# Streaming encoder step on eight cores: input slices in buffers of their own, loaded in pairs, and eleven empty matmuls ahead of slice 0's far columns

## The chip, the cores and the metric

The kernel runs on the eight cores of one Trainium2 chip, two dies of four cores. Each core runs the same program on its own data; nothing is exchanged between them. The metric is device time in microseconds of the slowest core.

## What is computed

The reference is one step of a one-layer encoder with two attention groups. Cut to what this change touches:

```
h = x * rsqrt(mean(x*x) + eps) * g_pre
[qA|kA|vA|zA|qB|kB|vB|zB] = h @ w_in          # x: 1024 prompt tokens + 16 per sample, D_MODEL 1024
oA = sliding-window attention with sinks;  oB = differential attention over all tokens
mix = concat(oA*silu(zA), oB*silu(zB)) @ w_out
x = x + RMSNorm(mix);  x = x + sigmoid(x @ w_gate) * RMSNorm(p @ w_ple)
```

Each core owns 128 prompt tokens and 16 sample tokens, and computes keys and values of all 1024 + 16 tokens (columns, TOK = 1040) for attention group B.

## The kernel before

**Layout.** The input comes feature-major: eight slices k of 128 features (partitions) by 1040 token columns, float32, 532 kB each. Columns 0 to 271 are the near ones (NEAR: the neighbour's and the own tile and the samples), 272 to 1039 the far ones. Weights come in blocks of 128 output columns (128 x 1024 floats, 512 KB) into six slots `w_raw`; `BLOCKS` gives their order, k0 and v0 (head 0 of keys and values) first.

**Products of full precision by three passes.** For k and v blocks a product is the sum of three matmuls, hi x hi, hi x lo, lo x hi (L517 to L519; L520 to L522 behind the change). The high parts are rounded copies: ACT makes `x_hi` (times the gain; L1033, L1036, L931) and `w_hi` (L923, L927), and DVE makes the low parts, `x_lo` (L1220) and `w_lo` (L1356, L1365; v0's first part is POOL's, L1172). TensorE can take slice k when both parts of it are there.

**The opening.** TensorE first runs twelve empty matmuls on a zeroed tile (L814), then k0 and v0 on slice 0's near columns, whose data come first; then, for k = 0 to 7, it waits for `x_hi_done` and `x_lo_done` of slice k and does k0 and v0 on it (slice 0: the far columns only). Features 2 to 7 of each weight block (`HEAD` = 2) are loaded apart, as k0's and v0's rest. Then come the column sums of squares (L565), which wait for `added`: ACT squares each slice (L935) into two buffers in turn, DVE adds them up (L1231, L1234), POOL does one of the adds (L1181, slice 4). Then four query blocks (L543), and so on through the layer.

**Orders.** Each engine runs its own program in the order written; semaphores tie them together. ACT's order is: slice 1's high part, k0's rest, slice 2's, v0's rest, square 0, then slice k's high part and the square of k - 2 in turn. DVE's is the low parts and adds likewise. SP issues all loads, in one queue: `load_x(k)` and `load_part` (heads and rests). Slices 0 and 1 lie in `x_first` (in the place of `v_tok`), 2 in `k_near`, 3 in `prob`, 4 and 5 in `early`; with NX = 6 buffers, slices 6 and 7 go into the buffers of 0 and 1, and SP waits ahead of each until DVE, ACT and POOL are done with what lay there. Behind them SP issues the four query blocks, small tables and the strip.

Of the kernel before, what the change touches and what calls it, by code (L numbers as in the profile page):

```python
# [16 lines left out]
F32 = mybir.dt.float32  # L17
F32R = mybir.dt.float32r
BF16 = mybir.dt.bfloat16
ALU = mybir.AluOpType  # L20
ACT = mybir.ActivationFunctionType
# [3 lines left out]
P = 128  # L25
D = 1024
KT = D // P
# [18 lines left out]
TOK = SEQ + DSEQ  # L46
NEAR = 2 * P + DSEQ
NOWN = P + DSEQ
OWN = slice(P, NEAR)
# [3 lines left out]

TILES = [0, P] + [NEAR + t * P for t in range(NT - 2)]
Y_PARTS = [slice(0, 2), slice(2, 4), slice(4, 6), slice(6, 7), slice(7, 8)]
PIECES = ((True, 0, 0, 256), (False, 0, 256, 256), (False, 256, 512, 512))
# [131 lines left out]
def encoder_step(nc, xT, pT, w_in, w_out, w_gate, w_ple, gains, lam_in, sinks_a, sinks_s, consts, strip, band,  # L188
                 sample_b, sample_a, pick, is_map, kb_cache, vb_cache, ka_cache, va_cache,
                 yT, kT_out, vT_out, rolled_k, rolled_v):  # L190
    with ExitStack() as ctx:
        mk = Maker(nc, ctx)
# [3 lines left out]
        x_hi, x_lo = mk.sb("x_hi", [P, KT, TOK], F32R), mk.sb("x_lo", [P, KT, TOK], F32R)  # L196
# [29 lines left out]


        k_near_flat = mk.sb("k_near", [P, BH * NEAR])
        k_far = [mk.sb(f"k_far{s}", [P, TOK - NEAR]) for s in range(2)]
        k_near = k_near_flat[:].rearrange("p (h c) -> p h c", h=BH)  # L230
        v_tok_at = -(-nc.sbuf_base // 32) * 32
        v_tok = mk.sb("v_tok", [P, NT, BH * P])
        x_first = nc.alloc_sbuf_tensor_at("x_first", [P, 2, TOK], F32, offset=v_tok_at)
        vT = mk.sb("vT", [P, TOK])
# [47 lines left out]

        x_raw = [x_first[:, 0, :], x_first[:, 1, :], k_near_flat[:, 0:TOK], prob[:, 0:TOK], early[:, 3 * TOK:4 * TOK], early[:, 4 * TOK:5 * TOK]]
        NX = len(x_raw)

# [15 lines left out]
        gain_in, consts_in, small_in, strip_in = mk.sem("gain_in"), mk.sem("consts_in"), mk.sem("small_in"), mk.sem("strip_in")  # L301
        x_in = [mk.sem(f"x_in{s}") for s in range(NX)]
        block_in = [mk.sem(f"block_in{s}") for s in range(SLOTS)]
# [50 lines left out]
        def wait_released(eng, b):  # L354

            if b in SPLIT:
                eng.wait_ge(w_lo_done, SPLIT[b] + 1)
            elif b in GATES_FIRST:
                eng.wait_ge(first_gates, GATES_FIRST.index(b) + 1)
            else:  # L360
                eng.wait_ge(block_used, pe_blocks.index(b) + 1)
# [70 lines left out]
        def _(sp):  # L432
# [9 lines left out]
            def load_x(k):  # L442
                if k >= NX:
                    sp.wait_ge(x_lo_done, k - NX + 1)
                    sp.wait_ge(squared, k - NX + 1)
                    sp.wait_ge(x_g_done, k - NX + 1)
                sp.dma_start(x_raw[k % NX], xT[:, k, :]).then_inc(x_in[k % NX], 16)

# [8 lines left out]
            sp.dma_start(x_raw[0][:, FAR], xT[:, 0, FAR]).then_inc(x_in[0], 16)  # L457
            load_x(1)
            load_part("k0", slice(HEAD, KT), block_in[slot_of("k0")])
            load_x(2)  # L460
            load_part("v0", slice(HEAD, KT), block_in[slot_of("v0")])
            for k in range(3, NX):
                load_x(k)
            sp.dma_start(consts_sb[:], consts).then_inc(consts_in, 16)
            for k in range(NX, KT):
                load_x(k)
            for i in range(2, SLOTS):
# [46 lines left out]
        def _(pe):  # L514
# [295 lines left out]


            pe.wait_ge(warm_clear, 1)
            for _ in range(12):
                pe.matmul(bank_ps[1][:].rearrange("p (n c) -> p n c", c=P), warm[:],  # L814
                          warm[:, None, :].to_broadcast([P, 4, P]), start=True, stop=True)
            pe.wait_ge(near_hi, 1)
            pe.wait_ge(near_lo, 1)
            for b in ("k0", "v0"):
                pe.wait_ge(head_lo[b], 1)
                all_tokens(b, 0, [0])  # L820
            for k in range(KT):
                pe.wait_ge(x_hi_done, k + 1)
                pe.wait_ge(x_lo_done, k + 1)
                for b in ("k0", "v0"):
                    if k == HEAD:
                        pe.wait_ge(w_lo_done, SPLIT[b] + 1)
                    last = all_tokens(b, k, range(1 if k == 0 else 0, 3))
                    if k == KT - 1:
                        last.then_inc(wide.full(b), 1)
# [82 lines left out]
        def _(act):  # L912
# [16 lines left out]
            def x_high(k):  # L929
                act.wait_ge(x_in[k % NX], 16 * (k // NX + 1))  # L930
                act.activation(x_hi[:, k, :], x_raw[k % NX], ACT.Copy, scale=g_pre[:, k:k + 1]).then_inc(x_hi_done, 1)  # L931

            def square(k):
                wait(act, added, k - 1)
                act.activation(squares[k % 2], x_raw[k % NX], ACT.Square).then_inc(squared, 1)  # L935

# [204 lines left out]
        def _(pool):  # L1141
# [33 lines left out]
            for k in range(KT):  # L1175
                pool.wait_ge(x_in[k % NX], 16 * (k // NX + 1))
                pool.tensor_scalar(x_g[:, k, :], x_raw[k % NX][:, OWN], g_pre[:, k:k + 1], None, ALU.mult).then_inc(x_g_done, 1)

# [39 lines left out]
        def _(dve):  # L1218
            def x_low_part(k, part):
                return dve.scalar_tensor_tensor(out=x_lo[:, k, part], in0=x_raw[k % NX][:, part], scalar=g_pre[:, k:k + 1],  # L1220
                                                in1=x_hi[:, k, part].bitcast(F32), op0=ALU.mult, op1=ALU.subtract)
# [419 lines left out]
```

## Time and profile before

| | |
|---|---|
| median of three runs | 232.27 us (231.09 to 232.72) |
| the profiled execution, its own time | 230.9 us |
| its span, slowest core (core 1) | 229.1 us (cores: 224.4 to 229.1) |
| TensorE busy | 217.6 us, 95% |
| DVE, ACT, POOL busy | 109.2, 77.1, 63.5 us |
| DMA | 35.65 MB, mean 156 GB/s |

The page and the trace are of one execution. Engines: PE is TensorE's matmuls, PEld its weight loads, DVE VectorE, ACT ScalarE, POOL GpSimd, SP the engine that issues the loads. Times in a timeline start with the core's first instruction. The number in brackets at a row's end is how long the engine stood idle before it, and what ended that. A granted clock of 1.00 is TensorE's 2.4 GHz, 0.50 is 1.2 GHz.

### The profile page before, as it was taken

Reading aid. Unit: us, or ns where it says so; the run is one execution under the profiler, and the core shown is the slowest. Engines: PE = TensorE matmul, PEld = TensorE weight load, DVE = VectorE, ACT = ScalarE, POOL = GpSimd, SP = SyncE. Lnnn points to the kernel's source line nnn. Section 1 sums busy time; section 2 is a strip of 40 time slices with the busy share of each in tenths; the row PEclk is TensorE's granted clock in tenths of the full one; section 3 lists DMA queues with packets and bytes.
Section 4 is the critical chain, followed back from the end, with each engine's and each line's share of the span. In section 5 each row is a group of like instructions: output and inputs, shape, how many; then the busy total and the mean of one; then the engine's idle time right before and its main releaser. Section 6 shows DMA issues by size and latency. Waiting matters only on the chain.

```text
span 229.1 us, 3835 instructions; the slowest of 8 cores (224.4 to 229.1 us)
## 1 busy us (share of the span) xinstructions
PE 217.6 (95%) x1572; PEld 201.1 (88%) x1572; DVE 109.2 (48%) x209; ACT 77.1 (34%) x149; POOL 63.5 (28%) x48
## 2 busy tenths in 40 slices
PE   8499999999999999999999999999799999999994
PEld 2299998999989988969899889998799978989994
DVE  0279892995165050542220269925445252239542
ACT  3578734503060123534230047304031431132411
POOL 2336910599135007638012008100000000112220
PEclk9859999999999999999999999999999999999999
DMA  6998995894688400114203093425980190895511
GB/s 108 236 367 231 303 252 173 202 268 174 185 277 191 173 1 0 41 53 135 77 0 92 0 248 122 152 63 141 279 311 6 20 314 5 223 303 210 169 69 52
DMA packets 14721, 35.65 MB, mean 156 GB/s; under 512 B 2784, under 2 KB 6880, under 8 KB 14576
## 3 DMA queue, kind: packets, MB, share of 16 engines
q1 hardware_dynamic: 14704, 35.41, 52.0%
q8 instruction: 12, 0.20, 0.3%
q14 instruction: 5, 0.04, 0.1%
HBM read 34.08 MB, written 1.44 MB: 155 GB/s over the span
## 4 chain that ended last, share of the span: by engine, by line
PE 84%; DMA 8%; DVE 4%; ACT 1%; issue 1%; SPq 1%; DVEq 0%
PE wide L517 15%; PE wide L518 14%; PE wide L519 14%; PE wide L543 7%; PE bank L543 6%; PE wide L807 5%; PE wide L784 4%; PE wide L600 3%; PE bank L623 3%; DMA w_raw<-w_out 3%; DMA x_first<-xT 3%; DMA w_raw<-w_in 2%; PE bank L612 2%; PE wide L796 1%; PE bank L579 1%; PE bank L769 1%
## 5 line engine op out<-in xcount | busy, mean ns | idle before, releaser
L517 PE MATMUL wide<-x_hi,w_hi 128*128 128x384 f32 (+1 forms) x208 | 69.8, 336 | 4.2 <-DVE x_lo L1220 2.6
L518 PE MATMUL wide<-x_lo,w_hi 128*128 128x384 f32 (+1 forms) x208 | 67.4, 324 | 0.0
L519 PE MATMUL wide<-x_hi,w_lo 128*128 128x384 f32 (+1 forms) x208 | 67.2, 323 | 0.0
L517 PEld LDWEIGHTS wide<-x_hi,w_hi 128*128 128x128 f32 x208 | 40.1, 193 | 7.2 <-issue 5.0
L518 PEld LDWEIGHTS wide<-x_lo,w_hi 128*128 128x128 f32 x208 | 40.2, 193 | 0.0
L519 PEld LDWEIGHTS wide<-x_hi,w_lo 128*128 128x128 f32 x208 | 40.0, 192 | 0.0
L1147 POOL TENSOR_TENSOR w_lo<-w_raw,w_hi 128x1024 fp32r<-128x1024 f32 x8 | 20.6, 2575 | 38.4 <-ACT w_hi L919 38.2
L1210 POOL TENSOR_TENSOR tail<-tail 128x288 f32<-128x288 f32 x4 | 3.2, 792 | 62.2 <-ACT tail L1006 62.2
L543 PEld LDWEIGHTS bank<-x_gained,w_raw 128*128 128x128 f32 x128 | 16.3, 190 | 3.3 <-issue 3.1
L543 PE MATMUL bank<-x_gained,w_raw 128*128 128x144 f32 x128 | 17.4, 289 | 1.4 <-DMA w_raw<-w_in 1.4
L784 PE MATMUL wide<-z,w_raw 128*128 128x144 f32 x128 | 17.1, 289 | 1.1 <-DMA w_raw<-w_out 0.6
L784 PEld LDWEIGHTS wide<-z,w_raw 128*128 128x128 f32 x128 | 16.1, 190 | 2.0 <-DMA w_raw<-w_out 1.0
L543 PEld LDWEIGHTS wide<-x_gained,w_raw 128*128 128x128 f32 x128 | 15.9, 190 | 0.3
L543 PE MATMUL wide<-x_gained,w_raw 128*128 128x144 f32 x128 | 16.2, 286 | 0.0
L1245 DVE TENSOR_TENSOR k_near<-wide,rms 128x272 f32<-128x272 f32 x3 | 1.3, 442 | 26.7 <-PE wide L519 26.7
L1161 POOL TENSOR_SCALAR strip_sb<-strip_sb 128x1024 f32<-128x1024 f32 x3 | 8.3, 2776 | 16.5 <-DVE nmax L1269 16.5
L956 ACT ACTIVATE prob<-prob,nmax 128x1024 f32<-128x1024 f32 x8 | 9.2, 1145 | 8.9 <-DVE nmax L1269 8.9
L807 PE MATMUL wide<-tail,w_raw 128*128 128x144 f32 x96 | 11.9, 286 | 0.0
L807 PEld LDWEIGHTS wide<-tail,w_raw 128*128 128x128 f32 x96 | 11.8, 190 | 0.0
L919 ACT ACTIVATE w_hi<-w_raw 128x1024 fp32r<-128x1024 f32 x8 | 8.3, 1053 | 10.2 <-DMA w_raw<-w_in 9.4
L1220 DVE SCALAR_TENSOR_TENSOR x_lo<-x_first,gain,x_hi 128x1040 fp32r<-128x1040 f32 (+2 forms) x5 | 7.6, 1520 | 6.3 <-ACT x_hi L1036 2.8
L1269 DVE CUSTOM_DVE_ANT_0 prob<-wide,strip_sb 128x1024 f32<-128x1024 f32 x8 | 9.5, 1223 | 0.0
(209 smaller groups left out, 299.7 us busy)
## 6 DMA issues: line engine op xcount, KB each, us to landing
w_raw<-w_in SPq DMA_DIRECT2D x24, 512.0 KB, 5.9
w_raw<-w_out SPq DMA_DIRECT2D x8, 512.0 KB, 7.8
w_raw<-w_gate SPq DMA_DIRECT2D x8, 512.0 KB, 8.7
w_raw<-kb_cache SPq DMA_DIRECT2D x4, 512.0 KB, 6.3
w_raw<-vb_cache SPq DMA_DIRECT2D x4, 512.0 KB, 6.8
x_first<-xT SPq DMA_DIRECT2D x3, 520.0 KB, 7.0
early<-xT SPq DMA_DIRECT2D x2, 520.0 KB, 11.6
tail<-w_ple SPq DMA_DIRECT2D x1, 1024.0 KB, 6.1
```

What stands on the lines that cost most here:

```text
L517: pe.matmul(out, hi, x_hi[:, k, columns], start=start, stop=False)
L518: pe.matmul(out, hi, x_lo[:, k, columns], start=False, stop=False)
L519: return pe.matmul(out, lo, x_hi[:, k, columns], start=False, stop=stop)
L543: last = pe.matmul(out, block(b)[:, k, :], moving[:, k, :], start=(k == 0), stop=(k == parts - 1))
L784: last = pe.matmul(in_pair(unit, j), block(f"out{j}")[:, k, :], merged[:, k, :], start=(k == 0), stop=(k == KT - 1))
L807: last = pe.matmul(in_pair(unit, j), block(f"gate{j}")[:, k, :], h[:, k, :], start=(k == 0), stop=(k == KT - 1))
L919: act.activation(w_hi[SPLIT[b] % 2][:], block(b), ACT.Copy).then_inc(w_hi_done, 1)
L956: act.activation(prob_b[:, m, :], prob_b[:, m, :], ACT.Exp, scale=-1.0, bias=nmax[:, n, m:m + 1], accum_out=norm[:, n, m:m + 1]).then_inc( ...
L1147: pool.tensor_tensor(w_lo[s % 2][:], block(b), w_hi[s % 2][:].bitcast(F32), ALU.subtract).then_inc(w_lo_done, 1)
L1161: pool.tensor_scalar(strip_sb[:], strip_sb[:], 0.25, None, ALU.mult).then_inc(strip_ready, 1)
L1220: return dve.scalar_tensor_tensor(out=x_lo[:, k, part], in0=x_raw[k % NX][:, part], scalar=g_pre[:, k:k + 1], in1=x_hi[:, k, part].bitcast ...
L1269: dve.tensor_tensor_reduce(prob_b[:, m, :], flat(wide.at(f"s{n}{m}"))[:, 0:SEQ], strip_sb[:], 1.0, HIGHEST, ALU.add, ALU.min, nmax[:, n, m ...
```

## The change

Slices get a place each: 0 to 2 in a wider `x_first` (still in the place of `v_tok`), 3 in `prob`, 4 and 5 in `x_middle` (a new name over `k_near` and `k_far`, which are written later), 6 and 7 in `early`. SP loads slices 1 and 2, 4 and 5, 6 and 7 with one transfer each, of 128 rows of 8320 bytes; a pair has one semaphore (that of its first slice, `FIRST_OF`). k0's and v0's rests follow the pair 1 and 2. SP's waits ahead of slices 6 and 7 are gone; the waits for the heads' low parts ahead of ka and va are new. TensorE gets eleven more empty matmuls between slice 0's near columns and the loop over slices.

```diff
--- before.py
+++ after.py
@@ -52,6 +52,7 @@
 FAR = slice(NEAR, TOK)
 
 TILES = [0, P] + [NEAR + t * P for t in range(NT - 2)]
+FIRST_OF = (0, 1, 1, 3, 4, 4, 6, 6)
 Y_PARTS = [slice(0, 2), slice(2, 4), slice(4, 6), slice(6, 7), slice(7, 8)]
 PIECES = ((True, 0, 0, 256), (False, 0, 256, 256), (False, 256, 512, 512))
 BAND = 2 * P
@@ -225,12 +226,14 @@
         rms = mk.sb("rms", [P, TOK])
 
 
+        k_at = -(-nc.sbuf_base // 32) * 32
         k_near_flat = mk.sb("k_near", [P, BH * NEAR])
         k_far = [mk.sb(f"k_far{s}", [P, TOK - NEAR]) for s in range(2)]
         k_near = k_near_flat[:].rearrange("p (h c) -> p h c", h=BH)
         v_tok_at = -(-nc.sbuf_base // 32) * 32
         v_tok = mk.sb("v_tok", [P, NT, BH * P])
-        x_first = nc.alloc_sbuf_tensor_at("x_first", [P, 2, TOK], F32, offset=v_tok_at)
+        x_first = nc.alloc_sbuf_tensor_at("x_first", [P, 3, TOK], F32, offset=v_tok_at)
+        x_middle = nc.alloc_sbuf_tensor_at("x_middle", [P, 2, TOK], F32, offset=k_at)
         vT = mk.sb("vT", [P, TOK])
         kaT, vaT = mk.sb("kaT", [P, NEAR]), mk.sb("vaT", [P, 3 * P])
         va_tok = mk.sb("va_tok", [P, 2, P])
@@ -280,8 +283,9 @@
         z_exp = early[:, 2816:2816 + KT * NOWN].rearrange("p (j t) -> p j t", j=KT)
         bias_sb, bias_sa = early[:, 4096:4096 + TOK], early[:, 4096 + TOK:4096 + TOK + WIN + DSEQ]
 
-        x_raw = [x_first[:, 0, :], x_first[:, 1, :], k_near_flat[:, 0:TOK], prob[:, 0:TOK], early[:, 3 * TOK:4 * TOK], early[:, 4 * TOK:5 * TOK]]
-        NX = len(x_raw)
+        x_last = early[:, 3 * TOK:5 * TOK].rearrange("p (k c) -> p k c", k=2)
+        x_raw = [x_first[:, k, :] for k in range(3)] + [prob[:, 0:TOK], x_middle[:, 0, :], x_middle[:, 1, :],
+                                                        x_last[:, 0, :], x_last[:, 1, :]]
 
         wide_ps = [mk.ps(f"wide{s}", [P, 3, 512]) for s in range(2)]
         bank_ps = [mk.ps(f"bank{s}", [P, 512]) for s in range(2)]
@@ -299,7 +303,7 @@
 
 
         gain_in, consts_in, small_in, strip_in = mk.sem("gain_in"), mk.sem("consts_in"), mk.sem("small_in"), mk.sem("strip_in")
-        x_in = [mk.sem(f"x_in{s}") for s in range(NX)]
+        x_in = [mk.sem(f"x_in{k}") for k in range(KT)]
         block_in = [mk.sem(f"block_in{s}") for s in range(SLOTS)]
         head_in = {b: mk.sem(f"head_in_{b}") for b in ("k0", "v0")}
         near_in = mk.sem("near_in")
@@ -353,6 +357,8 @@
 
         def wait_released(eng, b):
 
+            if b in head_lo:
+                eng.wait_ge(head_lo[b], 1)
             if b in SPLIT:
                 eng.wait_ge(w_lo_done, SPLIT[b] + 1)
             elif b in GATES_FIRST:
@@ -440,11 +446,10 @@
                 sp.dma_start(w_raw[i % SLOTS][:], sources[BLOCKS[i]]).then_inc(block_in[i % SLOTS], 16)
 
             def load_x(k):
-                if k >= NX:
-                    sp.wait_ge(x_lo_done, k - NX + 1)
-                    sp.wait_ge(squared, k - NX + 1)
-                    sp.wait_ge(x_g_done, k - NX + 1)
-                sp.dma_start(x_raw[k % NX], xT[:, k, :]).then_inc(x_in[k % NX], 16)
+                sp.dma_start(x_raw[k], xT[:, k, :]).then_inc(x_in[k], 16)
+
+            def load_pair(k, tile):
+                sp.dma_start(tile, xT[:, k:k + 2, :]).then_inc(x_in[k], 16)
 
             def load_part(b, part, sem):
                 sp.dma_start(block(b)[:, part, :], sources[b].rearrange("p (k c) -> p k c", k=KT)[:, part, :]).then_inc(sem, 16)
@@ -455,15 +460,13 @@
             sp.dma_start(x_raw[0][:, 0:NEAR], xT[:, 0, 0:NEAR]).then_inc(near_in, 16)
             load_part("v0", slice(0, HEAD), head_in["v0"])
             sp.dma_start(x_raw[0][:, FAR], xT[:, 0, FAR]).then_inc(x_in[0], 16)
-            load_x(1)
+            load_pair(1, x_first[:, 1:3, :])
             load_part("k0", slice(HEAD, KT), block_in[slot_of("k0")])
-            load_x(2)
             load_part("v0", slice(HEAD, KT), block_in[slot_of("v0")])
-            for k in range(3, NX):
-                load_x(k)
+            load_x(3)
+            load_pair(4, x_middle[:])
+            load_pair(6, x_last)
             sp.dma_start(consts_sb[:], consts).then_inc(consts_in, 16)
-            for k in range(NX, KT):
-                load_x(k)
             for i in range(2, SLOTS):
                 load_block(i)
             for dst, src in ((lam, lam_in), (sink_a, sinks_a), (sink_s, sinks_s), (band_sb, band), (map_sb, is_map),
@@ -809,15 +812,19 @@
                 last.then_inc(block_used, 1)
 
 
+            def keep_warm(times):
+                for _ in range(times):
+                    pe.matmul(bank_ps[1][:].rearrange("p (n c) -> p n c", c=P), warm[:],
+                              warm[:, None, :].to_broadcast([P, 4, P]), start=True, stop=True)
+
             pe.wait_ge(warm_clear, 1)
-            for _ in range(12):
-                pe.matmul(bank_ps[1][:].rearrange("p (n c) -> p n c", c=P), warm[:],
-                          warm[:, None, :].to_broadcast([P, 4, P]), start=True, stop=True)
+            keep_warm(12)
             pe.wait_ge(near_hi, 1)
             pe.wait_ge(near_lo, 1)
             for b in ("k0", "v0"):
                 pe.wait_ge(head_lo[b], 1)
                 all_tokens(b, 0, [0])
+            keep_warm(11)
             for k in range(KT):
                 pe.wait_ge(x_hi_done, k + 1)
                 pe.wait_ge(x_lo_done, k + 1)
@@ -927,12 +934,12 @@
                 act.activation(w_hi[SPLIT[b]][:, HEAD:KT, :], block(b)[:, HEAD:KT, :], ACT.Copy).then_inc(w_hi_done, 1)
 
             def x_high(k):
-                act.wait_ge(x_in[k % NX], 16 * (k // NX + 1))
-                act.activation(x_hi[:, k, :], x_raw[k % NX], ACT.Copy, scale=g_pre[:, k:k + 1]).then_inc(x_hi_done, 1)
+                act.wait_ge(x_in[FIRST_OF[k]], 16)
+                act.activation(x_hi[:, k, :], x_raw[k], ACT.Copy, scale=g_pre[:, k:k + 1]).then_inc(x_hi_done, 1)
 
             def square(k):
                 wait(act, added, k - 1)
-                act.activation(squares[k % 2], x_raw[k % NX], ACT.Square).then_inc(squared, 1)
+                act.activation(squares[k % 2], x_raw[k], ACT.Square).then_inc(squared, 1)
 
             def copy_v_tiles(n):
 
@@ -1173,8 +1180,8 @@
                                ALU.subtract).then_inc(head_lo["v0"], 1)
             pool.wait_ge(near_in, 16)
             for k in range(KT):
-                pool.wait_ge(x_in[k % NX], 16 * (k // NX + 1))
-                pool.tensor_scalar(x_g[:, k, :], x_raw[k % NX][:, OWN], g_pre[:, k:k + 1], None, ALU.mult).then_inc(x_g_done, 1)
+                pool.wait_ge(x_in[FIRST_OF[k]], 16)
+                pool.tensor_scalar(x_g[:, k, :], x_raw[k][:, OWN], g_pre[:, k:k + 1], None, ALU.mult).then_inc(x_g_done, 1)
 
             pool.wait_ge(squared, BY_POOL + 1)
             pool.wait_ge(added, BY_POOL)
@@ -1217,7 +1224,7 @@
         @program.vector
         def _(dve):
             def x_low_part(k, part):
-                return dve.scalar_tensor_tensor(out=x_lo[:, k, part], in0=x_raw[k % NX][:, part], scalar=g_pre[:, k:k + 1],
+                return dve.scalar_tensor_tensor(out=x_lo[:, k, part], in0=x_raw[k][:, part], scalar=g_pre[:, k:k + 1],
                                                 in1=x_hi[:, k, part].bitcast(F32), op0=ALU.mult, op1=ALU.subtract)
 
             def x_low(k):
```

SP's queue, from the load of slice 0's far columns on, first before (`x_first_50`, `k_near`, `prob`, `early` receive slices; `w_raw0` and `w_raw1` k0's and v0's rests):

```order
L457 DMA x_first_50<-xT 128x768
L447 DMA x_first_50<-xT 128x1040
L450 DMA w_raw0<-w_in 128x768
L447 DMA k_near<-xT 128x1040
L450 DMA w_raw1<-w_in 128x768
L447 DMA prob<-xT 128x1040
L447 DMA early<-xT 128x1040 x2
L464 DMA consts_sb<-consts 128x256
L447 DMA x_first_50<-xT 128x1040 x2
L440 DMA w_raw2<-w_in 128x1024
```

Here a load of a rest stands between slices 1 and 2 and between 2 and 3, and the last two slices wait behind the constants. SP's same stretch now:

```order
L462 DMA x_first_50<-xT 128x768
L452 DMA x_first_50<-xT 128x2080
L455 DMA w_raw0<-w_in 128x768
L455 DMA w_raw1<-w_in 128x768
L449 DMA prob<-xT 128x1040
L452 DMA x_middle_51<-xT 128x2080
L452 DMA early<-xT 128x2080
L469 DMA consts_sb<-consts 128x256
L446 DMA w_raw2<-w_in 128x1024
```

Slice 2 has moved ahead of k0's rest and into slice 1's transfer; slices 6 and 7 have moved ahead of the constants, where no wait stands before them.

TensorE's opening before, from the first empty matmuls to the first far columns (`wide0` receives k0's product, `wide1` v0's):

```order
L814 MATMUL bank1<-warm 128x512 x12
L517 MATMUL wide0<-x_hi,w_hi0 128x272
L518 MATMUL wide0<-x_lo,w_hi0 128x272
L519 MATMUL wide0<-x_hi,w_lo0 128x272
L517 MATMUL wide1<-x_hi,w_hi1 128x272
L518 MATMUL wide1<-x_lo,w_hi1 128x272
L519 MATMUL wide1<-x_hi,w_lo1 128x272
L517 MATMUL wide0<-x_hi,w_hi0 128x384
```

The first far matmul follows the last near one directly. TensorE's same stretch now:

```order
L817 MATMUL bank1<-warm 128x512 x12
L520 MATMUL wide0<-x_hi,w_hi0 128x272
L521 MATMUL wide0<-x_lo,w_hi0 128x272
L522 MATMUL wide0<-x_hi,w_lo0 128x272
L520 MATMUL wide1<-x_hi,w_hi1 128x272
L521 MATMUL wide1<-x_lo,w_hi1 128x272
L522 MATMUL wide1<-x_hi,w_lo1 128x272
L817 MATMUL bank1<-warm 128x512 x11
L520 MATMUL wide0<-x_hi,w_hi0 128x384
```

The eleven wait for nothing of their own; slice 0's far columns stand behind them. The orders of ACT, DVE and POOL are as before.

## Rows read from the trace of the kernel before

**Rows 1.** The cores: span from first to last instruction, mean granted clock.

```profile
core 1: 229.1 us, clock 0.983
...
core 4: 228.7 us, clock 0.993
...
core 7: 228.7 us, clock 0.993
```

**Rows 2.** Timeline, TensorE, core 1: start, length (us), line, tile, count, [idle before].

```profile
0.97 5.30 PE L814 MATMUL bank<-warm 128*128 128x512 bf16 x12 [0.97 <-DVE warm L1353]
...
7.84 0.28 PE L519 MATMUL wide<-x_hi,w_lo 128*128 128x272 f32 x1
10.69 0.66 PE L517 MATMUL wide<-x_hi,w_hi 128*128 128x384 f32 x1 [2.56 <-DVE x_lo L1220]
...
14.66 0.43 PE L517 MATMUL wide<-x_hi,w_hi 128*128 128x272 f32 x1
...
18.47 0.29 PE L517 MATMUL wide<-x_hi,w_hi 128*128 128x272 f32 x1
...
35.61 2.06 PE L565 MATMUL bank<-early,consts_sb 128*128 128x272 f32 x6
```

**Rows 3.** Stretches, core 1: busy us of PE, PEld, DVE, ACT, POOL; clock, DMA, GB/s.

```profile
8.20:10.60 2.40, 0.00 (x0) 0.00 (x0) 1.02 (x1) 1.31 (x2) 0.96 (x2) 0.86 0.93 263
10.70:16.60 5.90, 5.90 (x19) 5.90 (x20) 4.03 (x4) 4.50 (x6) 1.67 (x3) 0.50 1.01 357
...
36.00:60.00 24.00, 23.98 (x186) 22.83 (x185) 15.53 (x22) 7.26 (x10) 15.06 (x8) 1.00 0.67 198
```

**Rows 4.** Stretch 11.5 to 13 us, TensorE, cores 0 and 7 (first, last of eight).

```profile
11.50:13.00 1.50, 1.50 (x6) 0.50 0.97 307
...
11.50:13.00 1.50, 1.50 (x6) 0.50 0.98 277
```

**Rows 5.** Stretch, core 4, columns as in Rows 3.

```profile
11.40:14.40 3.00, 3.00 (x10) 3.00 (x11) 2.20 (x2) 1.47 (x3) 0.34 (x2) 0.50 0.98 359
```

**Rows 6.** Timeline, TensorE: start of the column sums, core 4, then core 7.

```profile
34.93 2.07 PE L565 MATMUL bank<-early,consts_sb 128*128 128x272 f32 x6
...
34.92 2.17 PE L565 MATMUL bank<-early,consts_sb 128*128 128x272 f32 x6 [0.38 <-DVE early L1234]
```

**Rows 7.** Timeline, DVE, core 1.

```profile
9.52 1.02 DVE L1220 SCALAR_TENSOR_TENSOR x_lo<-x_first,gain,x_hi 128x768 fp32r<-128x768 f32 x1 [2.79 <-ACT x_hi L1036]
11.42 1.30 DVE L1220 SCALAR_TENSOR_TENSOR x_lo<-x_first,gain,x_hi 128x1040 fp32r<-128x1040 f32 x1 [0.88 <-ACT x_hi L931]
...
24.98 1.33 DVE L1220 SCALAR_TENSOR_TENSOR x_lo<-x_first,gain,x_hi 128x1040 fp32r<-128x1040 f32 x1
26.89 3.44 DVE L1220 SCALAR_TENSOR_TENSOR x_lo<-x_first,gain,x_hi 128x1040 fp32r<-128x1040 f32 x1 [0.58 <-ACT x_hi L931]
30.25 3.92 DVE L1234 TENSOR_TENSOR early<-early 128x1040 f32<-128x1040 f32 x3
```

**Rows 8.** Timeline, DVE, core 4.

```profile
30.82 3.92 DVE L1234 TENSOR_TENSOR early<-early 128x1040 f32<-128x1040 f32 x3
```

**Rows 9.** Timeline, ACT, core 1.

```profile
8.55 0.94 ACT L1036 ACTIVATE x_hi<-x_first,gain 128x768 fp32r<-128x768 f32 x1 [1.93 <-DMA x_first<-xT]
10.22 1.16 ACT L931 ACTIVATE x_hi<-x_first,gain 128x1040 fp32r<-128x1040 f32 x1 [0.73 <-DMA x_first<-xT]
12.04 0.85 ACT L927 ACTIVATE w_hi<-w_raw 128x768 fp32r<-128x768 f32 x1 [0.65 <-DMA w_raw<-w_in]
13.63 1.17 ACT L931 ACTIVATE x_hi<-k_near,gain 128x1040 fp32r<-128x1040 f32 x1 [0.75 <-DMA k_near<-xT]
```

**Rows 10.** Timeline, ACT, core 4.

```profile
12.17 0.84 ACT L927 ACTIVATE w_hi<-w_raw 128x768 fp32r<-128x768 f32 x1 [0.40 <-DMA w_raw<-w_in]
14.15 1.16 ACT L931 ACTIVATE x_hi<-k_near,gain 128x1040 fp32r<-128x1040 f32 x1 [1.14 <-DMA k_near<-xT]
```

**Rows 11.** Timeline, POOL, core 1.

```profile
26.80 2.44 POOL L1181 TENSOR_TENSOR early<-early 128x1040 f32<-128x1040 f32 x1
```

## The prediction, made before the changed kernel was run

> **What bounds the kernel now.** I read the cores first, then TensorE's rows up to 38 us with the clock beside them, then DVE, ACT and POOL, each back from the wait that ended it. The time is that of the slowest core, and cores 1, 4 and 7 lie within 0.4 us of each other [rows 1], so a gain on one of them alone is worth almost nothing. On TensorE, core 1, three things are to be seen. It works on slice 0's near columns until 7.84 + 0.28 = 8.12 us, pauses 2.56 us for DVE's low part, and from 10.69 us doesn't wait again until the column sums start at 35.61 us [rows 2]. The clock begins to fall in the pause (0.86 in its mean) and stands at 0.50, the 1.2 GHz level, for 5.9 us behind it [rows 3]; half of that, 2.95 us of work, is lost. All eight cores show 0.50 between 11.5 and 13 us [rows 4]; on core 4 it holds only from 11.4 to 14.4 us, 1.5 us lost [rows 5]. And behind 36 us TensorE is busy 23.98 of 24 us at 1.00 [rows 3], so what is won or lost by 35.6 us shifts the rest. The rest lasts 193.5 us on core 1 (229.1 - 35.61), 193.8 on cores 4 and 7 (228.7 - 34.93 and 228.7 - 34.92) [rows 1, 2, 6].
>
> A second chain ends almost as late. The column sums also need the squares of all slices added. On core 1 DVE's last three adds run from 30.25 for 3.92 us, to 34.17 [rows 7], on core 4 to 30.82 + 3.92 = 34.74 [rows 8]; TensorE starts the sums there at 34.93, and on core 7 it already stands 0.38 us for that add [rows 6]. TensorE could be 3 us faster, and cores 4 and 7 would gain next to nothing unless this chain shortens too.
>
> **The change part by part.**
> *Eleven empty matmuls.* Twelve took 5.30 us at the start, 0.44 each [rows 2]. At the upper level (2.4 GHz) 512 columns should take half, so eleven take 2.4 us, and the level is the upper one there: the last near row of 272 columns is 0.28 long, as in the later full-clock stretch (0.29 at 18.47) [rows 2]. They fill 8.12 to 10.5 us, the far columns start at 10.69: cost nothing, hidden by the wait for DVE's far part. At 0.44 each they would end at 13.0 and push slice 0's far part to 15.1, which the wait for slice 1 (below) still covers. What they buy is slice 0's far part, 12 matmuls of 384 columns. A whole slice (6240 columns) takes (35.61 - 18.47)/6 = 2.857 us at full clock, the far part has 4608 of them: 2.11 us, where it took 10.69 to 14.66 before [rows 2]. It would end at 12.8 us.
>
> *Slices 1 and 2 as one load.* This works the other way. Slice 1 lands at 10.22 us, k0's rest at 12.04, slice 2 at 13.63: ACT starts each at once, the transfer its releaser [rows 9]. Now neither slice counts as landed before both have, and k0's rest comes behind them. Counting bytes in the order of delivery: slice 1 (532 kB) and k0's rest (393) were through at 12.04, the next 532 took 1.59 us, so the pair's 1065 kB are through at 12.04 + 1.59 x 140/532 = 12.46 us. Bounds: from slice 0's landing at 8.55, at the best rate of a stretch (357 GB/s), 8.55 + 2.98 = 11.5; at the rate between slice 1 and k0's rest (393 kB in 1.82 us, 216 GB/s), 13.5 [rows 3, 9]. I take 12.46, as it is read from the same bytes at the same time. From landing to the end of slice 1's low part is 11.42 + 1.30 - 10.22 = 2.50 us [rows 7, 9], and TensorE follows 0.15 us later, as on slice 0 (9.52 + 1.02 to 10.69) [rows 2, 7]: 15.1 us.
>
> The Trainium skill (DMA: Bandwidth & Descriptors, section on bandwidth) advises transfers of 1 MiB or more and lists 341 GB/s for 1 MB. By it, an estimate, the pair would land at 8.55 + 3.1 = 11.7 us and the sum would come out 0.75 us lower; the rows show 263 to 357 GB/s for smaller loads in a row already, so they leave it little to win.
>
> *TensorE then.* Ready for slice 1 at 12.8, it waits until 15.1: the pause of 2.56 us has moved 4 us on and become 2.3. Seven slices of 2.857 us follow, 20.0: 35.1 us against 35.61, 0.5 earlier. On core 4 k0's rest landed at 12.17 and slice 2 at 14.15 [rows 10], so the pair at 12.17 + 0.26 x 1.98 = 12.7; TensorE starts slice 1 at 15.35 and is done at 35.35 against 34.93: 0.4 later, as core 4 had lost less to the clock.
>
> *The rest of k0 and v0.* k0's rest now lands when slice 2 did (the same bytes ahead), 13.63. ACT does it first (0.85 [rows 9]), so slice 2's high part starts near 14.4 instead of 13.63, and all that follows on ACT and DVE is about 0.8 us later.
>
> *Own buffers, and slices 4 to 5 and 6 to 7 in pairs.* Before, the loads of slices 6 and 7 wait until slices 0 and 1 are used up, and DVE stands 0.58 us for slice 7 [rows 7]. That wait goes. Slices 1 to 7 and the two rests are 4.5 MB behind 8.55 us: landed by 21.2 us at 357 GB/s, by 25.7 at 263 [rows 3]. DVE wants slice 6 at 24.98 + 0.8 = 25.8, ACT 1.2 us before; only at the slow end is it late, by 1.1 us. What is late next is DVE and POOL themselves: slices 6 and 7 (1.3 each) and POOL's add (2.44 [rows 11]) do not overlap, as slice 7's low part took 3.44 instead of 1.3 us beside it [rows 7]. 25.8 + 5.0 + 3.92 = 34.8 on core 1 (+0.6, not +0.8, as the wait for slice 7 goes); on core 4 by the same shift 34.74 + 0.6 = 35.35, and the sums start 35.4. SP's queue behind (four weight blocks, small tables, the strip) moves forward and is wanted only after 36 us: nothing gained. The new waits of SP on the heads' low parts are met long before by DVE and POOL: nothing.
>
> *The sum.* Column sums start at 35.1 on core 1 (-0.5), 35.4 on core 4 (+0.45), and on core 7, taking core 4's shifts, 35.1 to 35.4. With the rests above: 228.6, 229.2 and 228.9 to 229.2 us; the slowest core ends 0.1 us behind the old 229.1. The profiled execution's own time is 230.9 us, 1.8 beyond its span and 1.4 below 232.27, the median of the three runs. The 0.1 us goes on the median: **232.3 us**.
>
> **The rivals.**
> *The clock falls again (slower).* The new pause of 1.8 to 2.3 us stands behind 2.1 us of far columns; one of 2.56 us was followed by the fall on core 1, and all eight cores fell. If it happens on core 1, 4 or 7, TensorE does the next slices at 0.50; 3.0 us of it cost 1.5 (core 4 before), 5.9 us cost 2.95 (core 1 before), and nothing hides them, since TensorE then works without a wait to the sums: 233.8, at most 235.2 us. For it: the pause is nearly as long. Against it: TensorE works through the 4.7 us ahead of it, where it stood idle for more than half before. It decides as soon as one of the three slow cores is hit.
> *The pairs land faster.* At 357 GB/s the pair lands at 11.5 us and both chains move 0.9 us forward: core 4 at 34.5, slowest span 228.3, 231.4 us. For it: fewer and longer rows of 8320 bytes. Against it: 263 GB/s from 8.2 to 10.6 us [rows 3], with rows of 3 and 4 KB alike. The Trainium skill's table (same page and section) points the same way, to 231.6 by its figure.
> *The rest decides.* Behind 35.6 us the same work follows, with waits for weights that depend on when the other cores load; a shift may meet them differently. No row prices it; the three runs shown spread from 231.09 to 232.72, so 0.8 us to either side, 231.5 to 233.1.
>
> **How the numbers follow.** The forecast (231.4 to 233.3 with the pair between its bounds) gets 0.45, the clock's fall 0.30, faster pairs 0.17, another rest 0.08. The range 230.2 to 234.6 holds the forecast, the short fall (0.20), faster pairs and another rest, each with the runs' spread of 0.8; it leaves out the long fall (0.10), and about 0.08 for a gain in loads and in the rest together. One per cent, 2.3 us, is about what a measurement of this kernel can tell from no change. Faster by more: only fast pairs and a lucky rest together, 0.10. Slower by more: the long fall, or the short one on a core that also meets more waits, 0.15. Within 1%: 0.75.
>
> **What would show it.** A row of eleven matmuls, about 0.22 us each; slice 0's far rows 0.18 us apart; TensorE's next wait, for slice 1's low part, ending near 15.1 us; slice 1's high part on ACT starting near 12.5, released by its transfer; no wait for slice 7; DVE's last adds ending near 34.8 (core 1) and 35.4 (core 4); sums starting at 35.1 to 35.4. A granted clock of 0.50 behind 15 us on a slow core means the slower rival, slice 1 at 11.5 the faster one. It is wrong altogether if the sums start before 34.0 us on all three slow cores, or if a wait stands behind 36 us that wasn't there.

## The result and the profile after

The changed kernel took 233.74 us (median of 10 runs, 233.05 to 249.97) beside 232.31 us of the kernel before (10 runs): ratio 1.0052, 95% interval 1.003 to 1.0075. It is slower by half a per cent, clear of the noise and within the 1% of the forecast; the forecast itself, no change at 232.3 us, is missed by 1.4 us. Runs like the one of 249.97 us, in which the cores of one die have a much lower granted clock (0.87 to 0.89 there), are left out of the ratios and of the tables below, but on the first chip of the experiments cores 0 to 3 have 0.87 to 0.92 in every run, so cores 4 to 7 alone are compared.

The profiled execution took 233.05 us. The cores' spans and mean clocks, to be read beside [rows 1]:

```profile
core 0: 230.5 us, clock 0.980
core 1: 227.8 us, clock 0.988
...
core 3: 230.9 us, clock 0.980
core 4: 230.1 us, clock 0.985
```

Core 1, the slowest before, now ends early; cores 0, 3, 4 and 7 (231.3 us) end last. TensorE's timeline on core 1, to be read beside [rows 2] (line numbers have moved by 3; the column sums are L568 now), with core 7's slices 1 and 2 and its sums as the last three rows:

```profile
7.76 2.55 PE L817 MATMUL bank<-warm 128*128 128x512 bf16 x11
11.05 0.41 PE L520 MATMUL wide<-x_hi,w_hi 128*128 128x384 f32 x1 [0.73 <-DVE x_lo L1227]
13.03 0.34 PE L522 MATMUL wide<-x_hi,w_lo 128*128 128x384 f32 x1
15.53 0.36 PE L520 MATMUL wide<-x_hi,w_hi 128*128 128x272 f32 x1 [2.16 <-DVE x_lo L1227]
...
36.81 2.34 PE L568 MATMUL bank<-early,consts_sb 128*128 128x272 f32 x6
...
15.98 0.56 PE L520 MATMUL wide<-x_hi,w_hi 128*128 128x272 f32 x1 [2.90 <-DVE x_lo L1227]
20.36 0.29 PE L520 MATMUL wide<-x_hi,w_hi 128*128 128x272 f32 x1
38.48 2.07 PE L568 MATMUL bank<-early,consts_sb 128*128 128x272 f32 x6
```

The eleven matmuls take 0.23 us each, slice 0's far part 2.3 us in place of 4, and the pause of 2.56 us has become one of 0.73 behind the matmuls and one of 2.16 ahead of slice 1. From there the seven slices take 21.3 us on core 1 (36.81 - 15.53) and 22.5 on core 7 (38.48 - 15.98, where its slice 1 starts), where 20.0 were expected. The stretches tell why; core 1, then core 7, columns as in [rows 3]:

```profile
8.10:13.20 5.10, 4.37 (x23) 2.81 (x20) 1.02 (x1) 1.25 (x2) 0.90 (x2) 1.00 0.98 299
16.00:19.00 3.00, 3.00 (x21) 3.00 (x20) 2.62 (x4) 3.00 (x4) 2.43 (x1) 1.00 1.02 349
26.00:34.00 8.00, 8.00 (x47) 8.00 (x46) 5.26 (x5) 4.47 (x5) 4.97 (x3) 0.81 1.00 242
...
16.00:19.00 3.00, 3.00 (x11) 3.00 (x12) 2.89 (x3) 3.00 (x5) 1.83 (x1) 0.50 1.05 355
26.00:34.00 8.00, 8.00 (x47) 8.00 (x46) 5.36 (x5) 4.85 (x5) 5.35 (x3) 0.81 1.03 263
```

The clock holds through slice 0 on all eight cores. Behind the new pause it stands at 0.50 for about 3 us on cores 0, 3, 4 and 7 and not on the other four: the four that fell are the four that end last. Core 7 needs 4.38 us for slice 1 (20.36 - 15.98), core 1, which did not fall, 2.94. And on all eight cores a granted clock of 0.81 shows from about 25 us until 33 us or later, which the first profile of the kernel before had on none. ACT and DVE on core 1, beside [rows 7, 9]:

```profile
8.91 0.94 ACT L1043 ACTIVATE x_hi<-x_first,gain 128x768 fp32r<-128x768 f32 x1 [2.49 <-DMA x_first<-xT]
12.89 1.16 ACT L938 ACTIVATE x_hi<-x_first,gain 128x1040 fp32r<-128x1040 f32 x1 [3.04 <-DMA x_first<-xT]
14.02 0.84 ACT L934 ACTIVATE w_hi<-w_raw 128x768 fp32r<-128x768 f32 x1
14.77 1.15 ACT L938 ACTIVATE x_hi<-x_first,gain 128x1040 fp32r<-128x1040 f32 x1
...
31.08 3.94 DVE L1241 TENSOR_TENSOR early<-early 128x1040 f32<-128x1040 f32 x3 [2.38 <-POOL early L1188]
```

Slice 1's high part waits 3.04 us for the pair and starts at 12.89, 2.7 us later than before. The last adds end at 35.02, well ahead of the sums at 36.81: TensorE, not the adds, is what the sums wait for.

### The profile page after: what moved, and what is told of

Same layout as the page of the kernel before. It is cut to its first block, busy times and chain, and to the rows that moved or that the text cites. A ratio compares the mean times of both kernels' runs of the same rounds, so it can differ in the third digit from the quotient of the medians.

```text
span 231.3 us, 3854 instructions; the slowest of 8 cores (227.0 to 231.3 us)
## 1 busy us (share of the span) xinstructions
PE 219.3 (95%) x1583; PEld 201.7 (87%) x1583; DVE 107.0 (46%) x209; ACT 76.5 (33%) x149; POOL 66.3 (29%) x48
## 4 chain that ended last, share of the span: by engine, by line
PE 83%; DMA 9%; DVE 4%; ACT 1%; SPq 1%; issue 1%; DVEq 0%
PE wide L520 15%; PE wide L521 14%; PE wide L522 14%; PE wide L546 7%; PE bank L546 6%; PE wide L810 5%; PE wide L787 5%; DMA x_first<-xT 4%; PE wide L603 3%; PE bank L626 3%; DMA w_raw<-w_in 2%; DMA w_raw<-w_out 2%; PE bank L615 2%; PE wide L799 1%; PE bank L582 1%; PE bank L772 1%
## 5 line engine op out<-in xcount | busy, mean ns | idle before, releaser
L1357 DVE TENSOR_SCALAR tail<-wide,gain 128x144 f32<-128x144 f32 x16 | 4.9, 361 | 8.6 <-ACT tail L1013 8.6
```

## The experiments

Theory A: the pair 1 and 2 makes slice 1 late; the pause moves behind the empty matmuls, and the clock falls in it on a part of the cores. Theory B: the empty matmuls bring the 0.81. Theory C: the own buffers and earlier loads do harm by themselves. The runs came from three chips, here P, Q and R in order; each chip's kernels are compared with its own runs of the kernel before. A ratio with its interval is given for chip Q alone.

### Chip P: each part alone

Pairs without matmuls:

```diff
-            keep_warm(11)
```

> The changed kernel without its eleven empty matmuls. Theory A (the late pair: slice 1 waits for the whole pair, and TensorE's pause in front of it costs the time and brings the 0.50 clock back): slice 0's far part runs at 0.50 from about 11 us and ends at about 15.0, so TensorE has hardly a pause ahead of slice 1 at 15.0 to 15.8; the column sums start at 35.5 to 36.5, time 232.5 to 233.5. Theory B (the eleven matmuls keep TensorE busy on all cores from the start, and that brings the 0.81 level of about 25 to 36 us): granted clock 1.00 from 24 to 36 us on all cores, column sums at least 1 us earlier than in the changed kernel, time 232.0 to 232.8. Theory C (the own buffers and the earlier loads as such hold the stage up): as the changed kernel, 233.5 to 234, with or without the matmuls.

Matmuls without the rest (kernel before, ahead of the loop over slices):

```diff
+            for _ in range(11):
+                pe.matmul(bank_ps[1][:].rearrange("p (n c) -> p n c", c=P), warm[:], ...)
```

> The kernel before with the eleven empty matmuls alone. Theory A: slice 1 lies ready at about 12.8 us, no pause and no 0.50 behind slice 0; the last slice waits for its x_lo, whose 3.44 us end at 30.3, the adds end at 34.2; column sums at 34.2 to 34.8 and time 231.0 to 231.6. Theory B: the 0.81 level shows from about 25 us to 34 us or later on all eight cores and takes about 1.9 us of the 2 won; column sums 35 to 36, time 231.8 to 232.8. Theory C: nothing to do with these matmuls, within 0.3 us of before, 232.0 to 232.6.

Own buffers with single loads (`FIRST_OF` = 0 to 7), without and with the matmuls:

```diff
-            load_pair(1, x_first[:, 1:3, :])
+            load_x(1)
             load_part("k0", slice(HEAD, KT), block_in[slot_of("k0")])
+            load_x(2)
             load_part("v0", slice(HEAD, KT), block_in[slot_of("v0")])
-            load_x(3)
-            load_pair(4, x_middle[:])
-            load_pair(6, x_last)
+            for k in range(3, KT):
+                load_x(k)
...
-            keep_warm(11)
```

> Own buffers for all slices as in the changed kernel, but eight single loads in the order of before (1, rest of k0, 2, rest of v0, 3 to 7), and no eleven matmuls. Theory A: slice 1 as in before, 0.50 until about 17 to 18 us, slices 6 and 7 no longer late; column sums 34.5 to 35.5, time 231.6 to 232.3. Theory B: clock 1.00 from 24 to 36 us, same time as theory A. Theory C: slower than before by 1 us or more, 233.2 to 234.

> The kernel of own buffers and single loads, with the eleven empty matmuls. Theory A: slice 1 follows slice 0 without a pause at 12.8 us, no 0.50 later, the adds end at about 34; column sums 33.8 to 34.4, time 230.7 to 231.4. Theory B: the 0.81 level from about 25 us on all cores lengthens slices 5 to 7 by 0.6 us each, column sums 34.5 to 35.5, time 231.5 to 232.3. Theory C: 233 or more.

| chip P, cores 4 to 7 | runs | mean span | median of the largest | sums start (profiled, mean) |
|---|---|---|---|---|
| before | 11 | 228.53 | 230.8 | |
| pairs only | 8 | 229.27 | 231.1 | 37.65 |
| matmuls only | 11 | 227.62 | 229.8 | 34.95 |
| own buffers, single | 8 | 228.33 | 230.6 | 35.98 |
| own buffers, single, matmuls | 8 | 227.56 | 229.35 | 35.22 |

The stretch 26 to 34 us, TensorE to POOL, clock, DMA: pairs only (core 6), own buffers with single loads (core 7), matmuls only (core 4); then, with matmuls only, core 4's slices 1, 2, 6 and 7 and its sums:

```profile
26.00:34.00 8.00, 8.00 (x46) 8.00 (x46) 5.25 (x5) 3.89 (x4) 4.40 (x2) 0.81 0.93 301
...
26.00:34.00 8.00, 8.00 (x47) 8.00 (x46) 5.21 (x5) 3.89 (x6) 3.91 (x2) 0.81 0.92 305
...
26.00:34.00 8.00, 8.00 (x47) 8.00 (x46) 5.13 (x5) 4.30 (x6) 3.84 (x2) 0.81 1.00 303
```

```profile
12.43 0.36 PE L517 MATMUL wide<-x_hi,w_hi 128*128 128x272 f32 x1
16.19 0.37 PE L517 MATMUL wide<-x_hi,w_hi 128*128 128x272 f32 x1 [0.65 <-issue]
...
27.96 0.31 PE L517 MATMUL wide<-x_hi,w_hi 128*128 128x272 f32 x1
...
31.16 0.31 PE L517 MATMUL wide<-x_hi,w_hi 128*128 128x272 f32 x1
...
34.36 1.94 PE L565 MATMUL bank<-early,consts_sb 128*128 128x272 f32 x5
```

Theory B falls as to the cause: the two kernels without the matmuls show 0.81 as well. Its price was too high: at 0.81 a slice takes 3.20 us (31.16 - 27.96 and 34.36 - 31.16), 0.34 over the 2.857 of full clock and not 0.6. With matmuls only, core 4 needs 34.36 - 12.43 = 21.9 us for seven slices instead of 20.0, but 0.65 of that is a pause ahead of slice 2. Theory C falls too: own buffers with single loads are no slower than before. The matmuls shorten the mean span by 0.9 us, own buffers beside them add nothing (227.56 against 227.62), and without the matmuls the pairs lengthen it by 0.7. The sums start 0.5 to 1.7 us behind the middles of theory A's ranges, as the 0.81 was in none of its sums.

### Chip Q: the kernel before and the change again, and the pause filled

> The kernel before, unchanged, looked at a second time. Theory A (the 0.81 level belongs to the chip and comes to any kernel of this family in most executions; the first look at before happened to miss it): granted clock 0.81 from about 23 to 25 us until 33 us or later on the cores of at least one die, column sums there at 35.5 to 37, own time 231.5 to 233. Theory B (the change brings the level): clock 1.00 from 24 to 36 us on all cores of an undisturbed die, column sums at 33.7 to 35.6 as in the first look, own time near 230.9.

> The changed kernel, unchanged, beside the others on the same chip. Late pair (slice 1 cannot start before the pair and its two conversions): slice 1 on TensorE at 15.0 to 16.0 on all cores, 0.50 behind the pause on about half of them, 1 to 2 us slower than before. Rival (the 0.81 level alone made the difference, and it is chance): within 0.5 us of before when both have it.

> Own buffers, single loads in the order of before, the eleven empty matmuls: the version that gained 1.45 us on the undisturbed die (largest span of cores 4 to 7 229.35 against 230.8 of before). Late pair: 1 to 1.5 us faster than before, 2 to 2.7 us faster than the changed kernel; slice 1 on TensorE at 12.5 to 13.6 and no 0.50. Rival (the 0.81 level): within 0.5 us of the changed kernel.

The changed kernel with ten more empty matmuls in the pause:

```diff
             for k in range(KT):
+                if k == 1:
+                    keep_warm(10)
                 pe.wait_ge(x_hi_done, k + 1)
```

> The changed kernel with ten further empty matmuls between slice 0's far columns and slice 1: they fill 13.1 to 15.4 us, the pause that the late pair leaves. If the 0.50 clock behind the pause is what costs: no core falls to 0.50 between 14 and 20 us, column sums of the slowest cores at 36.3 to 37.0 in place of 38, time 1.0 to 1.5 us below the changed kernel. If the lateness of slice 1 itself costs: slice 1 still starts at 15.0 to 16.0 and the time is within 0.5 us of the changed kernel.

| chip Q, all eight cores | runs | ratio to before (95%) | mean span | cores with a fall | sums start (profiled, mean) |
|---|---|---|---|---|---|
| before | 27 | | 226.78 | 210 of 216 | 34.79 |
| changed | 12 | 1.0045 (1.0018 to 1.0071) | 227.54 | 36 of 96 | 35.38 |
| changed, pause filled | 11 | 0.9990 (0.9968 to 1.0013) | 226.94 | 0 of 88 | 35.13 |
| own buffers, single, matmuls | 11 | 0.9979 (0.9956 to 1.0001) | 226.30 | 4 of 88 | 34.11 |

(A core counts as fallen where its mean clock is below 0.9965; 3 us at 0.50 leave 0.993. The mean doesn't say where in the run the fall lies.) The changed kernel, chip Q: core 2, which fell, and core 4, which didn't, each with its stretch behind the pause and at 26 us; their slices 1 and 2, core 2 first, and core 4's sums; then core 4 of the kernel with the pause filled, with its sums:

```profile
15.00:18.00 3.00, 3.00 (x13) 3.00 (x12) 2.34 (x4) 3.00 (x5) 2.20 (x1) 0.55 1.00 338
26.00:34.00 8.00, 8.00 (x53) 8.00 (x52) 5.24 (x5) 3.76 (x4) 4.28 (x2) 1.00 0.89 291
...
15.00:18.00 3.00, 2.54 (x16) 2.58 (x17) 3.00 (x4) 3.00 (x5) 1.46 (x1) 1.00 1.03 370
26.00:34.00 8.00, 8.00 (x52) 8.00 (x51) 5.24 (x6) 4.67 (x5) 5.19 (x3) 1.00 0.87 215
```

```profile
14.44 0.36 PE L520 MATMUL wide<-x_hi,w_hi 128*128 128x272 f32 x1 [1.79 <-DVE x_lo L1227]
18.92 0.29 PE L520 MATMUL wide<-x_hi,w_hi 128*128 128x272 f32 x1
...
15.46 0.36 PE L520 MATMUL wide<-x_hi,w_hi 128*128 128x272 f32 x1 [2.06 <-DVE x_lo L1227]
18.40 0.29 PE L520 MATMUL wide<-x_hi,w_hi 128*128 128x272 f32 x1
...
35.53 2.07 PE L568 MATMUL bank<-early,consts_sb 128*128 128x272 f32 x6
```

```profile
11.97 2.33 PE L817 MATMUL bank<-warm 128*128 128x512 bf16 x10
14.18 0.36 PE L520 MATMUL wide<-x_hi,w_hi 128*128 128x272 f32 x1
...
34.26 2.10 PE L568 MATMUL bank<-early,consts_sb 128*128 128x272 f32 x6
```

No core of the four kernels shows 0.81 here. The second profile of the kernel before came out as theory B had it, at 231.11 us and a clock of 1.00 from 24 to 36 us; but the changed kernel shows 1.00 there too, and it is slower by the same half per cent: the 0.81 is not what separates the two. On core 4 seven slices take 35.53 - 15.46 = 20.07 us, the forecast's 20.0. What separates them is counted over the runs. By their mean clocks (span times what is missing to 1.00) the 36 fallen cores lose 1.74 us, the other 60 0.12 us; 36/96 of the difference, 1.62, is 0.61 us for the mean core. The rows put a fall at 1.54 us: core 2's slice 1 takes 18.92 - 14.44 = 4.48 us, core 4's 18.40 - 15.46 = 2.94. In 11 of the 12 runs the slowest core is one that fell. Filling the pause takes the fall from every core and 0.60 us from the mean span, though slice 1 comes no earlier (14.2 to 15.7 us against 14.0 to 15.5); the median falls by 0.88 us, where 1.0 to 1.5 were expected, and its interval and the changed kernel's don't meet. So the fall is most of the 0.76 us by which the change lengthens the mean span; the 0.16 left is the lateness net of what the matmuls win, with what the ten fillers may delay, as slice 1 follows them without a wait on all eight cores. With single loads slice 1 is on TensorE at 12.5 to 14.3 us and the mean span is 0.48 us under that of before. The one fallen core of its profiled execution, core 2, fell not behind slice 0 but much later:

```profile
200.00:205.00 5.00, 5.00 (x27) 5.00 (x28) 0.74 (x3) 0.41 (x1) 0.00 (x0) 0.66 1.04 286
```

Against before the ratio of that version is not clear of 1; against the changed kernel it is, as the two intervals don't meet. Its expectation of 1 to 1.5 us under before was too high, as was that of 1 to 2 us for the change's loss. Which cores fall was not settled: core 2 fell behind a pause of 1.79 us, core 4 did not behind 2.06, nor core 1 behind 3.10.

### Chip R: which pair, and the next bound

Slices 1 and 2 single, 4 to 5 and 6 to 7 still pairs, with the matmuls:

```diff
-            load_pair(1, x_first[:, 1:3, :])
+            load_x(1)
             load_part("k0", slice(HEAD, KT), block_in[slot_of("k0")])
+            load_x(2)
```

> As the changed kernel, but slices 1 and 2 by single loads in the order of before; 4 to 5 and 6 to 7 stay pairs; the eleven empty matmuls stay. Theory A (the first pair alone does the harm: it makes slice 1 late, and on the cores where it lands latest the clock falls to 0.50): slice 1 on TensorE at 12.4 to 13.6 us, under 1 core in 10 falls to 0.50, time as the kernel of own buffers and single loads, 0.1 to 0.5% faster than before. Rival (any pair costs, since both of its slices wait for the second): slower than single loads by 0.5 us or more, ScalarE waiting for slice 4 by about 0.6 to 1.2 us.

> The kernel before with the eleven empty matmuls alone. Theory A (the matmuls keep the clock, the loads of before leave no pause to lose it in): slice 1 at 12.4 to 13.6 us, hardly a core at 0.50, but the sums wait for the adds of the squares, whose last three end at 33.4 to 35.2 as in before; the mean core 0.3 to 0.6 us shorter than before, ratio 0.996 to 0.999. Rival (the own buffers give the gain, not the matmuls): within 0.1% of before.

> The changed kernel without its eleven empty matmuls. Theory A: all cores fall to 0.50 behind the first pause as in before, now in front of a slice 1 that starts 1 to 2 us later; column sums 35.5 to 37, ratio to before 1.004 to 1.010. Rival (the matmuls hurt): as before or better, 0.998 to 1.002.

Own buffers, single loads, matmuls, and POOL's add on VectorE:

```diff
-            pool.wait_ge(squared, BY_POOL + 1)
-            pool.wait_ge(added, BY_POOL)
-            pool.tensor_tensor(total, total, squares[BY_POOL % 2], ALU.add).then_inc(added, 1)
...
-                if k - 2 != BY_POOL:
-                    add(k - 2)
+                add(k - 2)
```

> Own buffers, single loads, the eleven empty matmuls, and the add of slice 4's squares moved from POOL to VectorE, between the x_lo of slices 6 and 7. Theory A (with the matmuls and single loads TensorE is done at 32.8 to 33.5 and the adds of the squares, held up by POOL's add that starts only behind its own work at 27.5, set the start of the sums): the last add ends 1 to 1.4 us earlier, sums at 32.8 to 34, ratio to before 0.993 to 0.996. Rival (TensorE sets it, because x_lo of slice 7 comes 1.2 us later or because the last slices end no earlier): sums within 0.4 us of those of the kernel with POOL's add, ratio 0.997 to 0.999.

| chip R, all eight cores | runs | median time | mean span | sums start (profiled, mean) |
|---|---|---|---|---|
| before | 11 | 236.45 | 231.0 | |
| late pairs, matmuls | 7 | 234.93 | 230.1 | 35.47 |
| matmuls only | 6 | 234.91 | 230.1 | 35.59 |
| pairs only | 6 | 237.35 | 231.6 | 37.14 |
| own buffers, single, matmuls, add on VectorE | 7 | 234.43 | 229.8 | 35.56 |

The 0.81 stands on all eight cores of the four kernels profiled here, from 18 to 25 us on. On cores 4 to 7 alone the mean spans are 229.6, 228.6, 228.7, 230.2 and 228.5 us, much the same picture. The matmuls alone win 0.9 us in the mean span, where 0.3 to 0.6 was expected. Late pairs with single loads of 1 and 2 lose nothing against the matmuls alone, though ScalarE still waits 0.7 to 1.0 us for slice 4 on seven cores: that leaves the first pair, with k0's rest moved behind it, as the one that harms, though the changed kernel itself did not run on this chip. Pairs without the matmuls are the slowest, 0.9 us over before in the median and 0.6 in the mean span (ratio of the medians 1.0038, just under theory A's range). DVE's last adds and TensorE's sums of the last kernel, core 5:

```profile
28.20 3.92 DVE L1237 TENSOR_TENSOR early<-early 128x1040 f32<-128x1040 f32 x3
...
34.48 2.23 PE L567 MATMUL bank<-early,consts_sb 128*128 128x272 f32 x6
```

The adds end at 32.12, 2.4 us ahead of the sums, on the other cores 2.4 to 2.8 ahead: at 0.81 TensorE sets the start, as the rival said. Its time was off, though: 0.9% under before, as the matmuls win more on this chip than either theory had it; against the other two kernels with matmuls the 0.3 us is within their spread. Without the 0.81 it would be otherwise: own buffers with single loads and matmuls on chip Q, core 4, stand 0.39 us for the adds:

```profile
34.39 2.17 PE L568 MATMUL bank<-early,consts_sb 128*128 128x272 f32 x6 [0.39 <-DVE early L1241]
```

Whether the moved add wins there was not run.

## Why the prediction was right, and where it was wrong

- **The eleven matmuls: right.** 0.23 us each (0.22 forecast), hidden (on cores 3, 4 and 6 not by DVE, as the far columns follow them without a wait, but by the later pause), and the clock at 1.00 in slice 0's far part on all eight cores, which ends at 13.4 (12.8 forecast, slice 0 landing 0.4 us later than before).
- **The pair: right.** It is there 3.98 us behind slice 0 on core 1 (3.91 forecast), on core 4 at 12.43 us (12.7); slice 1 is on TensorE at 15.53 and 15.07 (15.1 and 15.35). 1065 kB in 3.98 us are 268 GB/s, on the level of the smaller loads before [rows 3], so the rival of faster pairs falls. The Trainium skill lists 341 GB/s for 1 MB, measured while the other core of a pair is idle (DMA: Bandwidth & Descriptors, section on bandwidth); that isn't reached here, and the measurement decides. Slice 2's high part starts at 14.77 (near 14.4 forecast), behind k0's rest as the prediction had it.
- **The adds: right.** They end at 35.02 on core 1 and 35.34 on core 4 (34.8 and 35.35 forecast).
- **Seven slices at 2.857 us: the step that failed.** The sum took full clock for all seven on cores 1, 4 and 7. That holds where nothing touches the clock (20.07 us on chip Q); in the profiled run it took 21.3 us on core 1 and 22.5 on core 7. On core 7 slice 1 is 1.4 us longer than on core 1, at 0.50 behind the new pause, and the 0.81, which is in no term of the sum, takes about 1.0 more. The fall to 0.50 was seen as a rival, with its mechanism, its condition (one of the three slow cores is enough) and its shorter price of 1.5 us (1.54 on chip Q); cores 4 and 7 fell, so by the prediction's own sign it is this rival that came. Its chance of 0.30 was too low: 4 of 8 cores fell in the profiled run, and 1 to 5 of 8 in each of twelve others. That the rival's 233.8 us lies so near the measured 233.74 is partly luck: core 7 lost 1.0 us to the 0.81 that it leaves out, and core 7's rest behind the sums was 1.0 shorter than the constant (231.3 - 38.48 = 192.8 us, not 193.8).
- **Three slow cores only: a choice that left out part of the loss.** Core 1 had lost most to the clock and had most to win. On chip Q each of the eight cores was the slowest in at least one of the 27 runs of the kernel before. So a loss on any of the eight counts, and cores that started slice 1 at 13.0 to 13.2 us before (0, 3 and 6) start it 1.4 to 2.1 us later now: the sums' mean start moves from 34.79 to 35.38. The forecast had core 1 gain 0.5 us by its sums; it gained by a rest of 191.0 us in place of 193.5 instead (227.8 - 36.81).
- **The rest behind the sums: no constant.** Over the 27 runs of before the spans of cores 0 and 1, 2 and 3, 4 and 5, 6 and 7 vary against each other (correlation -0.92, -0.86, -0.84, -0.85), with 3.1 us between the two; neighbours of different pairs don't (-0.08, 0.14, -0.10). In the 56 pairs of the 14 profiled runs the core that starts its sums later has the longer rest 47 times, and waits 1.24 us for weights there, the earlier one 0.34. TensorE's waits behind 36 us, kernel before on chip Q: core 4 (sums at 35.64, span 229.3), then core 5 (33.89, 224.6):

```profile
PE bank L543 <- DMA w_raw<-w_in: 1.8, 1, 1.8
PE wide L784 <- DMA w_raw<-w_out: 0.7, 1, 0.7
PE wide L517 <- DVE nmax L1269: 0.6, 1, 0.6
...
PE wide L517 <- DVE nmax L1269: 0.6, 1, 0.6
PE wide L784 <- DVE z L1494: 0.5, 1, 0.5
```

Core 5 has no wait for weights at all. The Trainium skill (HBM Reference, section on specifications) says that two cores share one memory's bandwidth; the spans that vary in pairs fit that, though no run here separates it from other causes. The falls are the nearest thing to a delay of one core alone: in 24 pairs of the changed kernel's runs on chip Q exactly one core has a fall; it ends later in 22, by 3.16 us on average over the 24, where the fall itself takes some 1.5. That lateness lengthens the rest is made likely by this and not shown, as the fall may strike cores that were late already.

## What to carry to other kernels

Merging two loads saved nothing here, where the first slice is what the next engine waits for: it then comes with the second, 1.0 to 3.2 us later on the sixteen cores profiled. Where empty matmuls hold the clock, look at every pause behind them too; a pause moved behind them can cost what they won. And where the slowest of several cores counts, sum a change over all cores: the slowest one in one profile is often another in the next run.

## What the runs showed of the hardware that was not expected

A granted clock of 0.81, between the two levels of 1.2 and 2.4 GHz: on chip P (cores 4 to 7) from 22 to 25 us, on R from 18 to 25 us, in every kernel profiled there, with or without the empty matmuls; on Q in none of four, with the same work. A slice takes 3.20 us there in place of 2.86: 12% more, where the clock by itself (1/0.81) would make it 23%. On cores 1 and 7 of the first changed run that came to 1.2 and 1.0 us over seven slices. The Trainium skill (TensorE: Matmul & The Clock Gate, Part 1) describes a limiter of current that takes a whole die to 13/16 of full clock while several of its cores run dense matmuls; the level agrees, 0.81, but on chip Q eight cores ran as densely at 1.00 (8.00 of 8 us busy in the stretch shown), and there the measurement decides. The kernel before was not profiled on P and R; its mean clock on cores 4 to 7 of P, 0.976, is that of the pairs alone (0.975), which show it, and on Q it is 0.988.
